# One joint factor for a pair of norms, a row copied earlier, transposes inside a stage, and products in another order

### What is the reference?

```python
def rms_norm(x, g):
    xf = x.astype(jnp.float32)
    y = xf * lax.rsqrt(jnp.mean(xf * xf, axis=-1, keepdims=True) + EPS)   # EPS = 1e-6
    return (y * g.astype(jnp.float32)).astype(x.dtype)

def modulation(cvec, w_mod, b_mod):
    m = jax.nn.silu(cvec) @ w_mod + b_mod
    return jnp.split(m[:, None, :], 6, axis=-1)
...
# end of the first block
        x = x + g2 * conv_glu_ffn(hx2, w_up[i], ffn_dw_w[i], ffn_dw_b[i], w_down[i])
    return rms_norm(x, final_g)
...
# start of the second block: a norm of the normed x
        f = swiglu(rms_norm_2(h, g_ffn1_pre[i]), w_ffn1_gate[i], w_ffn1_up[i], w_ffn1_down[i])
        h = h + 0.5 * rms_norm_2(f, g_ffn1_post[i])
...
# end of the second block
        f = swiglu(rms_norm_2(h, g_ffn2_pre[i]), w_ffn2_gate[i], w_ffn2_up[i], w_ffn2_down[i])
        h = h + 0.5 * rms_norm_2(f, g_ffn2_post[i])
        e = (p[i] @ w_ple_proj[i]) * jax.nn.sigmoid(h @ w_ple_gate[i])
        h = h + rms_norm_2(e, g_ple_post[i])
```

### Which lines change?

Four edits. The seam between the blocks computes the second norm's factor straight from the sums of squares of x and of x times gain, instead of normalizing x first; the squares of x go to ScalarE, and the normed x itself is written after the low parts of the operand. `mod_row("modB")` stands ahead of a split and eight taps. The transposes of token tile 0 for the gate run ahead of the last chunk of the down stage. The up stages' products with `xs` go over the two feature tiles (`o`) within `k`, first both 512-column products, then both of 256.

```diff
+        fin4, ssg2 = small[:, 152:156], small[:, 156:158]
...
             for t in range(TT):
+                pool.wait_ge(s["fin_sq"], 2 * t + 2)
+                pool.tensor_scalar(fss[:, t:t + 1], fin4[:, 2 * t:2 * t + 1], fin4[:, 2 * t + 1:2 * t + 2], EPS,
+                                   ALU.add, ALU.add).then_inc(s["fin_ss"], 1)
+                norm(3, (t,))
                 pool.wait_ge(s["fin_ss"], t + 1)
                 pool.tensor_tensor(fri[:, t:t + 1], fss[:, t:t + 1], minus_half, ALU.pow).then_inc(s["fin_ri"], 1)
-                pool.wait_ge(s["fin_ri"], t + 1)
-                chain(pool.tensor_tensor(fri_sq[:, t:t + 1], fri[:, t:t + 1], fri[:, t:t + 1], ALU.mult))
-                pool.wait_ge(s["ss_ready"], TT * 3 + t + 1)
-                chain(pool.tensor_scalar(ri[:, t:t + 1], ss[:, t:t + 1], fri_sq[:, t:t + 1], EPS, ALU.mult, ALU.add))
-                power(ri[:, t:t + 1], s["ri_ready"])
+            pool.wait_ge(s["fin_x"], TT)
...
             load_gain("g_mix_post_2", 1)
             load_gain("g_ffn2_post_2", 2)
 
@@ -999,19 +1000,24 @@
 
                         pe.wait_ge(s["up_sum"], (NPAIR - 1) * n + 2 * m + q // 2 - 1)
                     w = [r[(si + q) % NR][:, :].rearrange("p (k n) -> p k n", k=KD) for r in (whi, wlo)]
-                    for o in range(2):
-                        for k in range(KD):
-                            if norm is not None and o == 0 and k % 2 == 0:
-                                x_ready(norm, k // 2)
-                            if n == 0 and q % 2 == 0:
+                    if n == 0 and q % 2 == 0:
+                        for o in range(2):
+                            for k in range(KD):
+                                if norm is not None and o == 0 and k % 2 == 0:
+                                    x_ready(norm, k // 2)
                                 mm = product(acc[:, BANK[i + q], o * T:(o + 1) * T], xhi[:, k, :], xlo[:, k, :],
                                              w[0][:, k, o * P:(o + 1) * P], w[1][:, k, o * P:(o + 1) * P], False,
                                              k == 0, k == KD - 1)
-                                continue
-                            bank = acc[:, BANK[i + q] + o, :]
-                            pe.matmul(bank, w[0][:, k, o * P:(o + 1) * P], xs[:, k, :], start=(k == 0), stop=False)
-                            mm = pe.matmul(bank[:, T:2 * T], w[1][:, k, o * P:(o + 1) * P], xhi[:, k, :], start=False,
-                                           stop=(k == KD - 1))
+                    else:
+                        for k in range(KD):
+                            if norm is not None and k % 2 == 0:
+                                x_ready(norm, k // 2)
+                            for o in range(2):
+                                pe.matmul(acc[:, BANK[i + q] + o, :], w[0][:, k, o * P:(o + 1) * P], xs[:, k, :],
+                                          start=(k == 0), stop=False)
+                            for o in range(2):
+                                mm = pe.matmul(acc[:, BANK[i + q] + o, T:2 * T], w[1][:, k, o * P:(o + 1) * P],
+                                               xhi[:, k, :], start=False, stop=(k == KD - 1))
                     mm.then_inc(s["acc_ready"], 1)
...
+            def gate_transposes(t):
+                pe.wait_ge(s["f_x"], 4 + t + 1)
+                for k in range(KD):
+                    mm = pe.transpose(tp[:, k // 2, (k % 2) * T + t * P:(k % 2) * T + (t + 1) * P],
+                                      X[:, t, k * P:(k + 1) * P], ident)
+                    if k % 2:
+                        mm.then_inc(s["xt_ps"], 1)
+
             def ffn_down(n):
 
                 token_stage(SPLIT[f"down{n}"], ACC[f"down{n}"], 11, 2, 2, [(hhi, hlo, 0), (hhi, hlo, 1)], KF,
-                            lambda c: before_chunk(n, c), tail=2 if n == 2 else 4,
-                            hook=None if n == 2 else lambda: after_down(n))
+                            lambda c: before_chunk(n, c), tail=2 if n == 2 else 4, hook=lambda: after_down(n))
 
             def after_down(n):
 
+                if n == 2:
+                    pe.wait_ge(s["pw_done"], 4)
+                    gate_transposes(0)
+                    return
...
             ffn_down(2)
-            pe.wait_ge(s["pw_done"], 4)
...
-            gate_transposes(0)
             for c in range(4):
...
+            def final_square(t, b):
+                act.wait_ge(s["res_x"], 4 + 2 * t + b + 1)
+                act.activation(xs[:, 2 * t + b, :], X[:, t, b * 512:(b + 1) * 512], ACT.Square,
+                               scale=float(D) ** -0.5, accum_out=fin4[:, 2 * t + b:2 * t + b + 1])\
+                    .then_inc(s["fin_sq"], 1)
+
+            final_square(0, 0)
+            final_square(0, 1)
+            splits_to(SPLIT["up1"] + 1)
             edge_x(3, 0, vec("g_ffn1_pre_2", 8))
+            final_square(1, 0)
             splits_to(SPLIT["up1"] + 2)
+            final_square(1, 1)
             edge_x(3, 1, vec("g_ffn1_pre_2", 8))
+            act.wait_ge(s["fin_sq"], 2 * TT)
             edge_hi(3)
...
-            post(2, "down2")
+            post(2, "down2", parts=(0, 1, 2))
...
             gate_hi(0)
+            post(2, "down2", parts=(3,))
...
                 conv_taps(6)
+                if h == MOD_DONE["modB"]:
+                    mod_row("modB")
                 splits_to(SPLIT["g2"] + h + 2)
                 conv_taps(8)
-                if h == MOD_DONE["modB"]:
-                    mod_row("modB")
...
+            def final_gain(t, b):
+                at = slice(b * 512, (b + 1) * 512)
+                dve.tensor_tensor(XN[:, t, at], X[:, t, at], bc[:, 2, at], ALU.mult).then_inc(s["fin_g"], 1)
+                dve.wait_ge(s["fin_g"], 2 * t + b + 1)
+                half_square(t, b, modrow[:, :], XN[:, t, at], 0.0, ssg, "fin_half2", ssg2, "fin_ss2")
+
+            def final_scale(t):
+                dve.wait_ge(s["fin_ss"], t + 1)
+                dve.wait_ge(s["fin_ss2"], t + 1)
+                dve.tensor_scalar(ss[:, t:t + 1], fss[:, t:t + 1], EPS, ssg2[:, t:t + 1], ALU.mult, ALU.add)\
+                    .then_inc(s["ss_ready"], 1)
+                scale_tokens(3, t, XN)
+
+            for b in range(2):
+                residual("down0", 0, b, 1, 4)
+                final_gain(0, b)
+            final_scale(0)
+            residual("down0", 1, 0, 1, 4)
+            edge_x(3, 0, vec("g_ffn1_pre_2", 8))
+            final_gain(1, 0)
+            residual("down0", 1, 1, 1, 4)
+            final_gain(1, 1)
+            final_scale(1)
+            edge_x(3, 1, vec("g_ffn1_pre_2", 8))
+            edge_lo(3)
             for t in range(TT):
-                for b in range(2):
-                    at = slice(b * 512, (b + 1) * 512)
-                    residual("down0", t, b, 1, 4)
-                    half_square(t, b, XN[:, t, at], X[:, t, at], EPS, ssh, "fin_half", fss, "fin_ss")
-                    dve.wait_ge(s["fin_ss" if b else "fin_half"], t + 1)
-                    dve.tensor_tensor(XN[:, t, at], X[:, t, at], bc[:, 2, at], ALU.mult).then_inc(s["fin_g"], 1)
-                    dve.wait_ge(s["fin_g"], 2 * t + b + 1)
-                    half_square(t, b, modrow[:, :], XN[:, t, at], 0.0, ssg, "fin_half2", ss, "ss_ready")
                 dve.wait_ge(s["fin_ri"], t + 1)
-                dve.tensor_scalar(X[:, t, :], XN[:, t, :], fri[:, t:t + 1], None, ALU.mult).then_inc(s["fin_x"], 1)
-                dve.wait_ge(s["fin_x"], t + 1)
-                scale_tokens(3, t, X)
-                edge_x(3, t, vec("g_ffn1_pre_2", 8))
-            edge_lo(3)
+                dve.scalar_tensor_tensor(X[:, t, :], X[:, t, :], fri[:, t:t + 1], bc[:, 2, :], ALU.mult, ALU.mult)\
+                    .then_inc(s["fin_x"], 1)
+            dve.wait_ge(s["fin_x"], TT)
             splits_to(SPLIT["up1"] + 3)
```

More of the change, by code:

```diff
@@ L283 @@
 sc_ready nm_ready p_exp p_rec p_scaled pt_ps pt_done a_hi a_lo g_raw g_sig yb_done ya_done mg_full mg_hi mg_lo
-diag g1b_done g2b_ps g2b_done res_y res_x ss_half fin_half fin_half2 cv_act cv_dve glu_act g_sum up_sum h_full h_hi h_lo
-fin_ss fin_ri fin_g fin_x f_ss f_ri f_y f_x fgain
+diag g1b_done g2b_ps g2b_done res_y res_x ss_half fin_half2 cv_act cv_dve glu_act g_sum up_sum h_full h_hi h_lo
+fin_sq fin_ss fin_ss2 fin_ri fin_g fin_x f_ss f_ri f_y f_x fgain
 qk2 v2 z_ps z_abs z_exp z_ln sp_raw sp_ready arg_ready a_raw a_ready stick_o
@@ L319, in build @@
         minus_half = small[:, 136:137]
-        ssh, ssg, fri_sq = small[:, 144:146], small[:, 146:148], small[:, 148:150]
+        ssh, ssg = small[:, 144:146], small[:, 146:148]
         fss2 = small[:, 140:144]
         mssh = small[:, 150:152]
+        fin4, ssg2 = small[:, 152:156], small[:, 156:158]
         lnv = small[:, 138:140]
@@ L1539, in _, with post @@
             ffn_up(1)
-            def post(m, name, tiles=(0, 1)):
-                for j in range(2 * tiles[0], 2 * tiles[-1] + 2):
```

(2 more changed lines are left out.)

### Where does the old version spend its time?

The page is one execution under the profiler, slowest core; times in us unless marked ns, Lnnn a source line. Parts: engine busy times, 40 slices in busy tenths (PEclk is TensorE's granted clock), DMA queues, the critical chain, the costliest instruction groups (busy, mean ns, idle before and its releaser), DMA issues.

```text
span 1018.2 us, 14911 instructions
## 1 busy us (share of the span) xinstructions
PE 986.3 (97%) x5976; PEld 841.0 (83%) x5976; DVE 649.4 (64%) x846; ACT 472.4 (46%) x616; POOL 51.1 (5%) x91
## 2 busy tenths in 40 slices
PE   5999999999999999998999999999999999999997
PEld 2478877789899999887988888898988988888885
DVE  1278988456569877537677774374454677776355
ACT  3257355475256555332444443257654454444343
POOL 1121100000000000002000000010000100000000
PEclk8999999999999999999999999999999999999999
DMA  9863284674356555550755555345431365555511
GB/s 347 349 248 125 91 322 166 248 269 166 124 204 231 207 182 189 191 181 22 268 207 206 176 198 203 124 161 222 154 136 42 139 250 211 172 204 201 195 53 41
DMA packets 27522, 189.08 MB, mean 186 GB/s; under 512 B 3056, under 2 KB 3312, under 8 KB 5456
## 3 DMA queue, kind: packets, MB, share of 16 engines
q1 hardware_dynamic: 26192, 184.23, 49.3%
q0 software_dynamic: 1136, 4.06, 1.4%
q10 hardware_dynamic: 144, 0.07, 0.0%
HBM read 187.31 MB, written 1.05 MB: 185 GB/s over the span
## 4 chain that ended last, share of the span: by engine, by line
PE 86%; DVE 8%; ACT 2%; DMA 1%; issue 1%; POOL 1%; SPq 0%; DVEq 0%; POOLq 0%; ACTq 0%
PE acc L1012 18%; PE acc L1013 9%; PE acc L630 9%; PE acc L632 9%; PE acc L631 9%; PE acc L633 5%; PE acc L635 5%; PE acc L634 5%; PE acc L770 5%; DVE XN L1881 3%; PE acc L825 3%; DVE wlo L1686 2%; DMA early<-in_early 1%; PE acc L753 1%; PE acc L796 1%
## 5 line engine op out<-in xcount | busy, mean ns | idle before, releaser
L1686 DVE TENSOR_TENSOR wlo<-raw,whi 128x2048 fp32r<-128x2048 f32 x136 | 310.5, 2289 | 157.9 <-ACT whi L1273 157.5
L1273 ACT CAST whi<-raw 128x2048 fp32r<-128x2048 f32 x136 | 257.4, 1907 | 140.5 <-PE acc L632 78.1
L1012 PE MATMUL acc<-x_parts,whi 128*128 128x512 f32 x800 | 282.9, 398 | 0.0
L1013 PE MATMUL acc<-x_parts,wlo 128*128 128x256 f32 x800 | 224.6, 281 | 0.0
L1012 PEld LDWEIGHTS acc<-x_parts,whi 128*128 128x128 f32 x800 | 150.3, 188 | 36.7
L1013 PEld LDWEIGHTS acc<-x_parts,wlo 128*128 128x128 f32 x800 | 151.1, 189 | 0.0
L633 PE MATMUL acc<-x_parts,whi 128*128 128x256 f32 x448 | 129.2, 288 | 1.1 <-DVE FULL L1843 1.1
L635 PE MATMUL acc<-x_parts,wlo 128*128 128x256 f32 x448 | 127.5, 285 | 0.0
L634 PE MATMUL acc<-x_parts,whi 128*128 128x256 f32 x448 | 127.4, 284 | 0.0
L630 PE MATMUL acc<-whi,h_hi 128*128 128x512 f32 x264 | 103.3, 391 | 0.0
L632 PE MATMUL acc<-whi,h_lo 128*128 128x512 f32 x264 | 102.8, 389 | 0.0
(11 more groups left out here) (273 smaller groups left out, 1240.5 us busy)
## 6 DMA issues: line engine op xcount, KB each, us to landing
raw<-in_stream SPq DMA_DIRECT2D x164, 1024.0 KB, 4.9
early<-in_early SPq DMA_DIRECT2D x8, 1024.0 KB, 13.3
X<-in_x SPq DMA_DIRECT2D x2, 512.0 KB, 6.4
G<-in_ctx SPq DMA_DIRECT2D x1, 1024.0 KB, 6.9
bc<-in_g_ffn_post POOLq DMA_DIRECT2D x2, 512.0 KB, 4.0
MX<-in_bias POOLq DMA_DIRECT2D x1, 1024.0 KB, 6.8
out<-X SPq DMA_DIRECT2D x4, 256.0 KB, 2.1
bc<-in_final_g POOLq DMA_DIRECT2D x1, 512.0 KB, 3.9
```

Source lines behind the costliest of these rows:

```text
L1012: pe.matmul(bank, w[0][:, k, o * P:(o + 1) * P], xs[:, k, :], start=(k == 0), stop=False)
L1013: mm = pe.matmul(bank[:, T:2 * T], w[1][:, k, o * P:(o + 1) * P], xhi[:, k, :], start=False, stop=(k == KD - 1))
L1273: act.copy(whi[si_slot][:, :], raw[raw_slot][:, :]).then_inc(s["hi_done"], 1)
L1686: dve.tensor_tensor(wlo[slot][:, :], raw[raw_slot][:, :], whi[slot][:, :], ALU.subtract)\
```

### What were the times without the change?

| what | value |
|---|---|
| median of three runs (lowest, highest) | 1020.36 us (1016.5, 1021.62) |
| profiled execution, its time and its span | 1020.01 us, 1018.2 us |
| TensorE (PE) busy | 986.3 us, 97% of the span |
| VectorE (DVE) busy | 649.4 us, 64% |
| ScalarE (ACT) busy | 472.4 us, 46% |
| GpSimd (POOL) busy | 51.1 us, 5% |
| chain that ended last, by engine | PE 86%, DVE 8%, ACT 2% |
| matmuls of the up stages, L1012 and L1013 | 800 of each |
| longest waits of PE | 8.7 us at L813, 4.4 us at L753 in three, 3.4 us at L796 in two, 2.5 us at L729 |
| eight transposes (L753) at four later seam ends | 0.87 to 1.09 us |
| passes of VectorE at the seam | 128x512: 0.69 to 0.75 us; scaling of 128x1024: 0.75 us |
| a pass with three operands, 128x1024 (L2127) | 1.28 us |
| power on GpSimd (L496) | 0.55 us |
| last 80 products L770 of the two later seams | 8.93 us each |

### What did the forecast say?

The prediction took TensorE to bound the kernel almost everywhere the change acts. Its terms, 4.5 us (seam), 3.5 us (row), 0.7 us (gate) and 0 (up stages), summed to 8.7 us, giving 1011.7 us, range 1006 to 1017 us.

### What happened to the run time?

The kernel now needs 1.3% less time.

The changed kernel took 1005.43 us (median of four runs, 1004.62 to 1006.75) against 1018.43 us before, measured beside it: a ratio of 0.987 with a 95% interval of 0.9851 to 0.9889, or 13.0 us faster. The forecast was 8.7 us and a range that ends at 1006 us.

What follows compares the result with a forecast made beforehand.

Steps and rivals of the forecast that it cites:

- the seam: Between the blocks: TensorE's wait of 3.51 us for token tile 1 goes, another microsecond may return in the transposes; 4.5 us.
- the modulation's row: Row copied some 5 us earlier: most of TensorE's 2.48 us wait and about 1 us of slow products return; 3.5 us.
- the gate: At the gate, a TensorE stall of 0.67 us falls behind the down stage's last products; 0.7 us.
- the up stages: Products of 512 and 256 columns: same work in either order; 0 us, uncertain to a few microseconds over 800 repeats.
- token tile 1: At the seam, with the new order after the last output bank: ready near 476.8 us, as TensorE comes free.
- The two late passes: Writing the normed x at the seam: two passes of about 1.3 us each fall into slack of VectorE.
- The reading that the chain runs on TensorE: From the modulation's row the chain runs on TensorE up to 200.29 us, so most of the wait returns.
- The rival of a slower kernel: Up stages: second 256-column product waits for its weight load, 400 times 0.07 us, 28 us, giving 1040 us; slower: chance 0.06.

### Why was the prediction right in its direction and short in its size?

The forecast was 4.5 us at the seam, 3.5 us at the modulation's row, 0.7 us at the gate and nothing in the up stages, 8.7 us in sum and 1011.7 us; measured were 13.0 us (1018.43 to 1005.43 us). By the two traces these are 5.0 us at the seam, 3.6 us at the row, 3.2 us in the up stages and 0.95 us at the gate.

**The seam: right in size, the largest term.** The main cause of the gain is that TensorE no longer waits at the seam between the blocks. Its wait fell from 3.51 to 0.15 us, and the products behind it run at the full clock, where 481 to 485 us had 0.68 of it before. Between the same two products the changed kernel is 5.0 us shorter (4.5 forecast): 3.36 us of waiting, 0.9 us in the transposes, for which the forecast had a microsecond, and 0.8 us in the 80 products behind them, which it left out. With the seam's edit alone the kernel took 1012.37 us against 1019.25 us, 6.4 us less by the ratio (4.6 to 8.3 us). In that run's trace 5.0 us lie at the seam and 1.2 us in the second up stage, where the unchanged products went to a faster rate at a wait of 0.43 us. In the whole change the same 1.2 us can't be gained twice: its order of products gives the second stage 111.97 us already. That token tile 1 came as TensorE got free, as forecast, is in part luck. From the first of the two residual steps to the end of the scaling the forecast added up 4.2 us and the trace has 4.8 us, as the factor took 0.2 us instead of 0.1 us and had to wait 0.2 us for GpSimd's sum, with small pauses between the other steps; but these steps began 0.8 us behind the last output bank, where the forecast implies 1.4 us. The two errors cancel. The two late passes took 2.5 us, where 2.6 us were forecast, and brought TensorE no wait in the changed kernel.

**The modulation's row: right in size.** 3.5 us were forecast: most of a wait of 2.48 us, and a microsecond of slow products behind it. The two traces give 3.6 us there: the wait, 1.6 us of slow products, less a new wait of 0.54 us that the forecast did not have. The early copy alone made the kernel 3.7 us faster (ratio 0.9964, 0.9948 to 0.9979). The reading that the chain runs on TensorE from the wait to the scores of head 6, so that the gain isn't lost to VectorE, held.

**The gate: as forecast in the traces.** 0.7 us forecast, 0.95 us in the traces: the stall of 0.67 us is gone. It wasn't run alone. The three other edits alone, multiplied (0.9977 x 0.9964 x 0.9937 = 0.9878), leave 0.8 us of the measured 0.987 for it, but the three intervals together are wider than that by far, so the times neither show nor refute it.

**The up stages: the step that failed.** The forecast put the new order at zero, since "the work is the same in either order". The work is; its rate isn't. The three stages are 0.3, 1.3 and 1.6 us shorter in the changed kernel, 3.2 us in sum. With the order alone the kernel took 1016.86 us against 1019.31 us (ratio 0.9977, 0.9967 to 0.9986), and its stages are 3.4 us shorter in sum. A sign of it stood in the profile: a product of 512 columns had 0.234 us of the chain in the up stages, while in the down stages, where all have 512 columns, they start every 0.227 us. Plainer still, in the first up stage the same pair of products took 0.353 us in every other chunk and 0.347 us in the chunks between. I took the higher price for granted instead of asking what made it. With this term the sum would have been 12 us.

**What makes the order cheaper** is shown in part. It is not the turn between banks: two and two within one bank gave the same 111.7 us per stage. It is not a fixed price for every change of size either: four and four took 112.25 us, longer than two and two with twice the changes, and a strict alternation with another bank after each pair took 111.19 us in the second up stage, twice, and 113.31 us in the third. Alternating products have a slow rate (0.353 us per pair) and a fast one (0.347 us). In the kernel before both later stages were in the slow one, and the first changed between them from chunk to chunk, as in all five traced kernels whose pairs alternate there. So the rate goes by the place in the program, not by chance, and other banks after each pair changed it in the second stage alone. Two and two ran at 0.697 us per four (0.348 us per pair) in all three kernels that have it, nearly the fast rate; what it gains is that no stage with it stayed at the slow one. What puts a stage into the slow rate is open; it ended once within a stage, at a single short wait.

**The rival of a slower kernel** was that the second of two 256-column products waits for its weight load, for 28 us in sum. Two of them take 0.23 us together in the changed kernel, 0.115 us each: nothing of it happened.

**The range** ended at 1006 us, 0.6 us above the result. It allowed "a few microseconds" for the order in words, but its lower end left 5.7 us for that and for the noise of the reference, which alone lay 1.9 us lower beside the changed kernel (1018.43 us) than in the figure the forecast started from (1020.36 us).

**The clock.** In the kernel before the granted clock was 0.62 over 172.0 to 176.5 us and 0.68 over 481.0 to 485.0 us, each time right behind a wait of TensorE and down to 0.50 in the middle (173.5 to 176.0 and 481.0 to 483.0 us), and it was 1.00 in both places once the waits were gone. How much such a wait costs is not fixed. With the row's copy untouched, the low clock behind its wait of 2.5 us lasted about twice as long in two other traces (in one of them 0.57 over 171 to 179 us, where the kernel before has 0.79 over 172 to 180 us), and from the squares for the keys' norm to the scores of head 6 they took 88.7 us instead of 87.15 us. At the seam the same happened in two more, at 83.8 and 84.1 us instead of 82.8 us. The edits of these kernels lie elsewhere, so the 3.6 and 5.0 us are what the two waits cost in one execution, and another can pay 1.0 to 1.6 us more for either. TensorE: Matmul & The Clock Gate, a page of the Trainium skill, says in its section on the HAM clock gate that the array's clock has two levels and that "the default state is throttled, and activity releases the throttle". The traces agree with the two levels, 0.50 and 1.00 of full speed, and in both places the low one follows a wait in which TensorE did nothing.

### What carries over to other kernels?

Price a wait of TensorE with what follows it: here 2.48 us of waiting cost 3.6 us and 3.51 us cost 5.0 us in one trace, because the products behind it ran at the lower clock, and 1.0 to 1.6 us more in others. Where a long loop on the bounding engine takes more per product than the same product takes elsewhere in the same profile, ask for the cause before calling a reordering neutral: 0.005 us on each of the 640 pairs of two stages was a quarter of this gain. Run such a reordering alone and compare the loop's own time in the trace, as it is far steadier (0.02 us between stages at the same rate) than the kernel's time (several us between runs).

### What did the runs show of the hardware that was not expected?

The same stream of float32 products (512 and 256 columns in turns, each with its own weight load) has two steady rates at the full clock, 0.353 and 0.347 us per pair. A stage of 320 pairs stays in one of them: 113.3 us or 111.2 us. The first up stage, in chunks of 16 pairs with other products between, changes from one to the other at each chunk. In one trace the rate changed within a stage, at a wait of 0.43 us, from 0.353 to 0.347 us.

The Trainium skill's page TensorE: Matmul & The Clock Gate gives, in its section on the back-to-back issue gap, N / 2.4 + 2.5 ns for a product by itself at the full clock. An estimate by it is 216 + 109 = 325 ns for such a pair. The traces here show 347 to 353 ns, and 227 ns for one product of 512 columns in the down stage; the measurement decides.

The low clock behind one and the same wait does not always last as long. Four traces of kernels that left the place itself alone had it for about twice the time of the kernel before, twice behind the row's wait and twice behind the seam's. What decides it is open; with the traces at hand it can't be tied to an edit.
